# Cache copies of the latent sample attention issued from ScalarE's instruction stream instead of SyncE's

## The chip, the core and the metric

The kernel runs on 1 core of one Trainium2 chip. The core has five engines that run their own instruction streams and meet at semaphores: PE (TensorE, the matmuls; PEld is its weight load), DVE (VectorE), ACT (ScalarE), POOL (GpSimd) and SP (SyncE). Data moves between HBM and the on-chip buffer, or from one place in HBM to another, on 16 DMA engines; an instruction on SP, ACT or POOL starts such a transfer, and a semaphore rises by 16 when it has landed. The metric is the device time of one execution in microseconds (us), lower is better.

## The reference, cut to what matters

The program is one inference step of a two-layer decoder for one prompt of 256 tokens and 8 sample sequences of 8 new tokens each. Layer 0 mixes tokens by multi-head latent attention beside a dilated sliding-window attention. Of the latent attention only the sample part matters here: for each sequence 2048 cached rows (a latent of 256 numbers and a rotated key of 32) are found by a page table, and the scores of 8 heads by 8 tokens are taken against them.

```python
mla_past = cache_mla[i][page_table].reshape(B, past_len, KV_LORA + D_ROPE)
...
s = jnp.einsum('bqhc,bkc->bhqk', q_lat, ckv) + jnp.einsum('bqhr,bkr->bhqk', q_rope, krope)
s = s.astype(jnp.float32) * MLA_SCALE
s = jnp.where((k_pos[None, :] <= q_pos[:, None])[None, None], s, -jnp.inf)
p = jax.nn.softmax(s, axis=-1).astype(ckv.dtype)
return jnp.einsum('bhqk,bkc->bqhc', p, ckv)
```

The sliding-window attention also returns its caches, moved on by the 8 new rows. For the window of 2048 that is

```python
kv_g = jnp.concatenate([prefix, kv_new], axis=1)
new_bufs.append(kv_g[:, -win:])
```

so 2040 old rows of 4 KB go from an input to an output for each sequence, unchanged. Nothing on the chip reads that output.

## The kernel before, in words

The kernel is a chain of stages, each a block in which every engine has its own stream, with a meeting of all engines at its end. The stages around the change are, in order: the latent attention of the prompt, that of the samples (`mla_sample`, which calls the shared `attend_sample` under the name `mls`), a short product with the value weights (`mla_values_stage`), and the large input projection of the window attention (`gemm_stage` under the name `win`, whose weights are the tile `win_w`).

In `attend_sample` the 8 sequences u = 0 to 7 are taken in pairs, the middle pairs in a hardware loop. Two buffers (slots) hold the cached rows, the tile `ms_pages`, 16 pages of 128 rows by 1152 bytes for each sequence. Both the keys and the values are read out of these pages ("shared"), so the pages of u+1 can be loaded only when the products with the values of u-1 are done (semaphore `o_ready`).

- SP, for each u: waits for `o_ready`, starts the 16 page loads of u+1 in four parts of four pages (L1528), starts a 9 KB load of the sequence's own new rows (`ms_rows_new`, L1532), and then, in the kernel before, starts the copies of u (L167).
- PE, for each u: transposes the pages of u+1 in 12 groups as their parts land (L885; three groups to a part), transposes the output of u-1 (L906), makes the scores of u+1 (L898), transposes the probabilities of u (L923), multiplies them with the values of u (L933) and raises `o_ready`.
- ACT, for each u: copies the transposed groups of u+1 out of PSUM (L951), copies the transposed probabilities of u (L975 and L980), and takes the exponential for u+1 (L957), for which it waits for a maximum from DVE.
- DVE takes scores, maxima, sums and outputs; POOL stages the queries.

The copies are those of `copy_of_sequence`: three transfers of 510 rows, from HBM to HBM, for each sequence. They raise the semaphore `swa_copied`, for which only the last block of the program waits. The rest of the cache copies stands in a list that other stages work off from SP (L159); that list is not touched. In the whole kernel before, ACT starts no transfer.

```python
def copy_of_sequence(self, eng, u):
    for r in range(0, COPIED_IN_LOOP * COPY_ROWS, COPY_ROWS):
        dst = self.io["swa_sample2"][0, ds(u, 1), r:r + COPY_ROWS].rearrange("b w c h d -> (b w) (c h d)")
        src = self.io["cache_swa_w2048"][0, ds(u, 1), r + DEC_S:r + DEC_S + COPY_ROWS]
        eng.dma_start(dst, src.rearrange("b w c h d -> (b w) (c h d)")).then_inc(self.copied, 16)
```

In the stage `win`, SP starts the weight chunks of 2 MB (L271), PE multiplies them (L295), and POOL starts the loads of the bias tables (`e_bias_p`, L1348).

Of the kernel before, what the change touches and what calls it, by code (L numbers as in the profile page):

```python
# [59 lines left out]
def wait(eng, sem, n):  # L60

    if not isinstance(n, int) or n > 0:
        eng.wait_ge(sem, n)
# [19 lines left out]
def repeat_ends(eng, n, body):  # L83

    body(0, False)
    if n == 3:
        body(1, False)
    elif n > 3:
        with eng.Fori(1, n - 1) as i:
            body(i, False)  # L90
    body(n - 1, True)
# [698 lines left out]
def attend_sample(k, name, a):  # L790
# [7 lines left out]
    with ExitStack() as ctx:  # L798
# [27 lines left out]
        def bank(first, n, slot, count):  # L826

            return first + (n if count % 2 == 0 else n + slot) % 2

        @block.sync  # L830
        def _(sp):
            def load_keys(u, slot):

                ready = [a["prepare_keys"](sp, u, j) if a.get("prepare_keys") else None for j in range(len(parts))]
                for j in range(len(parts)):


                    if a["shared"]:
                        wait(sp, o_ready, u - 1)
                    elif isinstance(u, int) and u < a["slots"]:  # L840
                        pass
                    else:
                        sp.wait_ge(turned, G * (u - a["slots"]) + sum(parts[:j + 1]))
                    a["load_keys"](sp, u, slot, j, k_landed[slot][j], ready[j])

            def body(i, last):
                for slot in range(2):
                    u = 2 * i + slot
                    if not (last and slot == 1):
                        load_keys(u + 1, 1 - slot)  # L850
                    wait(sp, o_ready, u + 1 - a["slots"])
                    a["load_values"](sp, u, slot, v_landed[slot])
                    if a.get("copy"):
                        a["copy"](sp, u)

            if a.get("setup_loads"):
                a["setup_loads"](sp)
            load_keys(0, 0)
            repeat_ends(sp, PAIRS, body)
            if a.get("ahead"):  # L860
                a["ahead"](sp)
# [83 lines left out]
        @block.scalar  # L945
        def _(act):
            def take_keys(u, slot):
                for g in range(G):
                    act.wait_ge(turned, G * u + g + 1)
                    for dst, src in a["key_copies"](g, k.ps[:, bank(0, g, slot, G), :]):  # L950
                        last = act.activation(dst, src, ACT.Copy)  # L951
                    last.then_inc(kT_ready, 1)

            def exponential(u):
                act.wait_ge(max_ready, u + 1)
                wait(act, p_turned, PG * u)
                act.activation(p[:, :], s[:, :], ACT.Exp, bias=stat[:, 1:2], scale=a["scale"],  # L957
                               accum_out=stat[:, 2:3]).then_inc(exp_done, 1)

            def body(i, last):  # L960
                for slot in range(2):
                    u = 2 * i + slot
                    more = not (last and slot == 1)
                    if more:
                        act.wait_ge(scored, C * (u + 1))
                        take_keys(u + 1, 1 - slot)
                    wait(act, o_ready, u)
                    for g, ks in enumerate(pgroups):
                        act.wait_ge(p_turned, PG * u + g + 1)
                        b = bank(4, g, slot, PG)  # L970
                        full = [kk for kk in ks if blocks[kk][1] == P]
                        if full:
                            nf = len(full)
                            src = k.ps[:, b, 0:nf * P].rearrange("p (a b) -> p a b", a=nf)
                            ins = act.activation(pT[:, full[0]:full[0] + nf, :], src, ACT.Copy)  # L975
                        if len(full) < len(ks):
                            j, nr = len(full), len(ks) - len(full)
                            rows = blocks[ks[j]][1]
                            src = k.ps[0:rows, b, j * P:(j + nr) * P].rearrange("p (a b) -> p a b", a=nr)
                            ins = act.activation(pT[0:rows, ks[j]:ks[j] + nr, :], src, ACT.Copy)  # L980
                        ins.then_inc(pT_ready, 1)
                    if more:
                        exponential(u + 1)

            take_keys(0, 0)
            exponential(0)
            repeat_ends(act, PAIRS, body)

        @block.vector
        def _(dve):  # L990
# [5 lines left out]
            def maxima(u, slot):  # L996
                wait(dve, exp_done, u)
                for c, (c0, n, _) in enumerate(a["chunks"]):
                    dve.wait_ge(scored, C * u + c + 1)
                    dst, src = s[:, c0:c0 + n], k.ps[:, bank(2, c, slot, C), 0:n]  # L1000
                    bias = a["bias"](c0, n)
                    if bias is None:
                        dve.tensor_copy(dst, src).then_inc(s_taken, 1)
                    else:
                        dve.scalar_tensor_tensor(out=dst, in0=src, scalar=a["bias_scale"], in1=bias,
                                                 op0=ALU.mult, op1=ALU.add).then_inc(s_taken, 1)
                dve.wait_ge(s_taken, C * (u + 1))
                chained = Chain(dve, chain, UNIT * u)
                chained(dve.reduce_max(stat[:, 0:1], s[:, :], AX))
                if a["halves"]:  # L1010
                    swapped(chained, slice(4, 5), slice(0, 1))
                    chained(dve.tensor_max(stat[:, 0:1], stat[:, 0:1], stat[:, 4:5]))
                dve.tensor_scalar(out=stat[:, 1:2], in0=stat[:, 0:1], scalar1=-a["scale"], scalar2=None,
                                  op0=ALU.mult).then_inc(max_ready, 1)
# [1490 lines left out]
```

## Time and profile before

| what | us |
|---|---|
| median of 3 runs | 3344.01 |
| lowest and highest of them | 3334.15 and 3353.18 |
| the profiled execution, its own time | 3352.74 |
| its span, first to last instruction | 3350.9 |
| PE busy in the span | 2865.4 |
| DVE busy in the span | 1509.8 |
| ACT busy in the span | 545.6 |

The trace is one execution, and 1.8 us of its time lie outside the span. It is 0.3% above the median of the runs, within their spread. Times in the rows below are microseconds from the start of the span. A row of a timeline gives the start, the duration, the engine, the line of the kernel and the operation, the tile written and the tiles read, how many instructions are merged, and in brackets how long the engine stood idle ahead of it and what ended that.

### The profile page before, as it was taken

The page shows a single profiled execution, that of the slowest core. Times are in us where ns is not written, and L with a number is a line of the kernel's source. Part 1 is how long each engine was busy: PE and PEld are TensorE (multiplying, and loading weights), DVE is VectorE, ACT ScalarE, POOL GpSimd, SP SyncE. Part 2 cuts the span into 40 slices and gives each one's busy share as a digit, 9 for nine tenths or more (in the row PEclk, how much of TensorE's full clock was granted, in tenths as well). Part 3 has the DMA queues.
Part 4 walks back from the last instruction along what each step waited for, and adds up shares of the span by engine and source line. Part 5 has one row for each costly group of instructions (what it writes and reads, how often), then busy time and mean ns, then how long its engine had stood idle before and what let it go on. Part 6 is the DMA issues. An engine that isn't in the chain of part 4 may idle for free. (4 is left out here: it accounts for less than half of the span.)

```text
span 3350.9 us, 45159 instructions
## 1 busy us (share of the span) xinstructions
PE 2865.4 (86%) x17313; PEld 2338.8 (70%) x17313; DVE 1509.8 (45%) x3598; ACT 545.6 (16%) x1380; POOL 607.6 (18%) x642
## 2 busy tenths in 40 slices
PE   5947768877598869999989997978769999989997
PEld 3524433555445458999989996645448999989997
DVE  1411200032121149969955552022328979975553
ACT  1323300144211311111100001001311112100000
POOL 0000040000000002324443330000001324443330
PEclk7768889988799879999999998989889999999998
DMA  3359977889751635989989995222632999989995
GB/s 121 120 169 309 311 215 252 289 239 273 218 187 52 237 127 207 375 300 348 349 334 409 409 399 195 101 90 100 245 131 105 373 347 321 351 321 409 409 409 200
DMA packets 275160, 867.70 MB, mean 259 GB/s; under 512 B 30625, under 2 KB 54210, under 8 KB 272423
## 3 DMA queue, kind: packets, MB, share of 16 engines
q1 hardware_dynamic: 198932, 593.14, 50.8%
q0 software_dynamic: 76032, 271.88, 21.5%
q8 instruction: 130, 2.13, 0.3%
q14 instruction: 66, 0.54, 0.0%
HBM read 846.23 MB, written 109.08 MB: 285 GB/s over the span
## 5 line engine op out<-in xcount | busy, mean ns | idle before, releaser
L2312 PE MATMUL ps<-xT,p0e_uT 128*128 128x192 f32 x2048 | 346.2, 328 | 13.1 <-DMA p0e_uT<-in_peer_uT 7.6
L2312 PE MATMUL ps<-xT,p1e_uT 128*128 128x192 f32 x2048 | 345.8, 328 | 13.0 <-issue 7.5
L2312 PEld LDWEIGHTS ps<-xT,p0e_uT 128*128 128x128 f32 x2048 | 334.4, 191 | 15.9 <-DMA p0e_uT<-in_peer_uT 9.6
L2312 PEld LDWEIGHTS ps<-xT,p1e_uT 128*128 128x128 f32 x2048 | 335.0, 192 | 14.8 <-issue 7.8
L2338 PE MATMUL ps<-p1e_S,p_qT 128*128 128x192 f32 x2048 | 337.0, 327 | 6.1 <-DMA p_qT<-in_peer_v 5.4
L2338 PE MATMUL ps<-p0e_S,p_qT 128*128 128x192 f32 x2048 | 337.2, 327 | 5.8 <-DMA p_qT<-in_peer_v 5.4
L2338 PEld LDWEIGHTS ps<-p1e_S,p_qT 128*128 128x128 f32 x2048 | 332.4, 190 | 10.4 <-DMA p_qT<-in_peer_v 9.3
L2338 PEld LDWEIGHTS ps<-p0e_S,p_qT 128*128 128x128 f32 x2048 | 332.4, 190 | 10.3 <-DMA p_qT<-in_peer_v 9.2
L2116 DVE SCALAR_TENSOR_TENSOR h_tok<-p0e_rows,p0e_dots,h_tok 128x1024 f32<-128x1024 f32 x127 | 163.2, 1285 | 142.8 <-DMA p0e_rows<-in_peer_v,p0e_expert 130.6
L2116 DVE SCALAR_TENSOR_TENSOR h_tok<-p1e_rows,p1e_dots,h_tok 128x1024 f32<-128x1024 f32 x127 | 163.1, 1284 | 141.0 <-DMA p1e_rows<-in_peer_v,p1e_expert 134.8
L2006 POOL DMA_INDIRECT p0e_rows<-in_peer_u,p0e_expert x128 | 152.3, 1190 | 392.4 <-DVE p0e_dots L2105 211.3
L2006 POOL DMA_INDIRECT p1e_rows<-in_peer_u,p1e_expert x128 | 151.8, 1186 | 393.0 <-DVE p1e_dots L2105 211.4
L446 PE MATMUL ps<-xT,nx_w 128*128 128x320 f32 x640 | 172.8, 432 | 0.0
L2006 POOL DMA_INDIRECT p0e_rows<-in_peer_v,p0e_expert x128 | 125.6, 981 | 197.8 <-DVE h_tok L2116 176.4
L2006 POOL DMA_INDIRECT p1e_rows<-in_peer_v,p1e_expert x128 | 125.6, 981 | 195.6 <-DVE h_tok L2116 173.6
L446 PEld LDWEIGHTS ps<-xT,nx_w 128*128 128x128 f32 x640 | 121.6, 190 | 51.6 <-issue 1.4
L2105 DVE CUSTOM_DVE_ANT_0 p1e_rows<-p1e_rows,x_tok 128x1024 f32<-128x1024 f32 x128 | 154.8, 1218 | 2.8 <-DVE p1e_S L2023 1.3
L2105 DVE CUSTOM_DVE_ANT_0 p0e_rows<-p0e_rows,x_tok 128x1024 f32<-128x1024 f32 x128 | 154.8, 1218 | 2.4 <-DVE p0e_S L2029 0.8
L885 PE MATMUL ps<-ident,ms_pages 128*128 128x128 f32 (+1 forms) x384 | 69.0, 335 | 85.5 <-DMA ms_pages<-in_cache_mla 80.6
L443 PE MATMUL ps<-nx_w,m_memT 128*128 128x512 f32 x256 | 115.6, 612 | 19.1 <-DMA nx_w<-in_mem_wk 15.6
L295 PE MATMUL ps<-win_w,xT 128*128 128x512 f32 x192 | 90.8, 635 | 39.0 <-DMA win_w<-in_attn_w_in 39.0
L885 PEld LDWEIGHTS ps<-ident,ms_pages 128*128 128x128 f32 (+1 forms) x384 | 47.3, 152 | 106.6 <-DMA ms_pages<-in_cache_mla 56.8
(456 smaller groups left out, 3596.0 us busy)
## 6 DMA issues: line engine op xcount, KB each, us to landing
p_qT<-in_peer_v SPq DMA_DIRECT2D x256, 512.0 KB
p0e_uT<-in_peer_uT SPq DMA_DIRECT2D x128, 512.0 KB
p1e_uT<-in_peer_uT SPq DMA_DIRECT2D x128, 512.0 KB
out_swa_sample<-in_cache_swa_w SPq DMA_DIRECT2D x32, 2040.0 KB, 18.4
m_cache<-in_cache_mem_kv SPq DMA_DIRECT2D x32, 1024.0 KB, 6.1
ms_pages<-in_cache_mla SPq DMA_DIRECT2D x128, 144.0 KB, 2.7
ss_kcache<-in_cache_swa_w SPq DMA_DIRECT2D x72, 256.0 KB, 13.2
ss_vcache<-in_cache_swa_w SPq DMA_DIRECT2D x72, 256.0 KB
```

Of the source, the lines that this page charges most:

```text
L295: mm = pe.matmul(k.ps[0:rows, 4 * s + j, 0:chunk], aT[:, c, t0:t0 + rows], wv[:, c, :], start=(c == 0), stop=(c == kc - 1))
L443: mm = pe.matmul(k.ps[0:rows, 4 * s + j, 0:chunk], aT[:, c, t0:t0 + rows], wv[:, c, :], start=(c == 0), stop=(c == kc - 1))
L446: mm = pe.matmul(k.ps[:, 4 * s + j, 0:aT.shape[2]], wv[:, c, j * P:(j + 1) * P], aT[:, c, :], start=(c == 0), stop=(c == kc - 1))
L885: mm = pe.transpose(k.ps[0:w, bank(0, g, slot, G), j * P:(j + 1) * P], src(slot), k.ident[:, :])
L2006: pool.indirect_dma_start(out=gr[:, n % NG, :], out_offset=None, in_=io[table].rearrange("l e d -> (l e) d"), in_offset=bass.IndirectOffse ...
L2105: dve.tensor_tensor_reduce(out=gr[:, n % NG, :], in0=gr[:, n % NG, :], in1=k.x[:, 0, :], scale=1.0, scalar=0.0, op0=ALU.mult, op1=ALU.add, ...
L2116: dve.scalar_tensor_tensor(out=acc, in0=gr[:, (HK + n) % NG, :], scalar=dots[:, n:n + 1], in1=acc, op0=ALU.mult, op1=ALU.add).then_inc(row ...
L2312: mm = pe.matmul(k.ps[:, SB[i % len(SB)], 0:TD], ur[:, i % NU, c, :], k.xT[:, c, D0:T], start=(c == 0), stop=(c == KC - 1))
L2338: mm = pe.matmul(k.ps[:, c // 2, c % 2 * TD:(c % 2 + 1) * TD], vr[:, i % NV, c * P:(c + 1) * P], S[:, i, :], start=False, stop=(i == STEPS ...
```

## The change

The call of `copy` leaves the end of SP's body for a sequence and stands at the end of ACT's body for that sequence, behind the exponential of the next one. The transfers themselves, their sizes and their semaphore are the same.

```diff
@@ attend_sample, SP @@
                     wait(sp, o_ready, u + 1 - a["slots"])
                     a["load_values"](sp, u, slot, v_landed[slot])
-                    if a.get("copy"):
-                        a["copy"](sp, u)
-
             if a.get("setup_loads"):
@@ attend_sample, ACT @@
                         ins.then_inc(pT_ready, 1)
                     if more:
                         exponential(u + 1)
+                    if a.get("copy"):
+                        a["copy"](act, u)
```

Only the stage `mls` passes a `copy`; the three other uses of `attend_sample` have none.

## Rows read from the trace of the kernel before

**Rows 1.** The page: the head.

```profile
span 3350.9 us, 45159 instructions
```

**Rows 2.** Windows between ends of value products: length, busy times, PE clock, DMA share, GB/s.

```profile
249.05:276.68 27.63, 21.10 (x163) 13.05 (x162) 5.25 (x15) 9.55 (x17) 0.72 (x4) 0.88 0.96 316
...
389.61:415.57 25.96, 20.05 (x164) 12.17 (x162) 5.25 (x15) 9.53 (x17) 0.00 (x0) 0.93 0.93 296
415.57:427.02 11.45, 8.13 (x80) 6.94 (x78) 1.87 (x7) 1.34 (x3) 0.00 (x0) 0.70 1.10 361
427.02:453.60 26.58, 4.86 (x35) 2.90 (x34) 0.58 (x2) 1.75 (x4) 19.85 (x33) 0.71 0.94 320
```

**Rows 3.** Waits of SP in the stage.

```profile
SPq L1528 <- PE ps L933: 35.7, 6, 8.0
```

**Rows 4.** Timeline of PE: first page transposes of u = 2 to 7, then the tail.

```profile
254.55 6.89 PE L885 MATMUL ps<-ident,ms_pages 128*128 128x128 f32 x32 [5.50 <-DMA ms_pages<-in_cache_mla]
...
281.83 3.33 PE L885 MATMUL ps<-ident,ms_pages 128*128 128x128 f32 x16 [5.14 <-DMA ms_pages<-in_cache_mla]
...
311.39 9.04 PE L885 MATMUL ps<-ident,ms_pages 128*128 128x128 f32 x48 [8.04 <-DMA ms_pages<-in_cache_mla]
...
339.70 6.04 PE L885 MATMUL ps<-ident,ms_pages 128*128 128x128 f32 x32 [5.13 <-DMA ms_pages<-in_cache_mla]
...
367.69 9.46 PE L885 MATMUL ps<-ident,ms_pages 128*128 128x128 f32 x48 [6.76 <-DMA ms_pages<-in_cache_mla]
...
394.17 4.81 PE L885 MATMUL ps<-ident,ms_pages 128*128 128x128 f32 x24 [4.55 <-DMA ms_pages<-in_cache_mla]
...
421.50 5.16 PE L933 MATMUL ps<-ms_pages,mls_pT 128*64 128x128 f32 x64 [1.44 <-DMA ms_rows_new<-out_mla_rows_sample]
...
453.60 30.22 PE L295 MATMUL ps<-win_w,xT 128*128 128x512 f32 x64 [20.59 <-DMA win_w<-in_attn_w_in]
```

**Rows 5.** Timeline of SP: starts of transfers in the stage and after it.

```profile
249.24 8.77 SPq L1528 DMA_DIRECT2D ms_pages<-in_cache_mla  x16
...
258.47 1.81 SPq L167 DMA_DIRECT2D out_swa_sample<-in_cache_swa_w  x3
276.88 9.14 SPq L1528 DMA_DIRECT2D ms_pages<-in_cache_mla  x16
...
398.79 1.87 SPq L167 DMA_DIRECT2D out_swa_sample<-in_cache_swa_w  x3
...
401.62 1.77 SPq L167 DMA_DIRECT2D out_swa_sample<-in_cache_swa_w  x3
433.88 1.16 SPq L271 DMA_DIRECT2D win_w<-in_attn_w_in  x2
```

**Rows 6.** Timeline of ACT: an exponential, and the stage's last instruction.

```profile
272.86 1.16 ACT L957 ACTIVATE mls_p<-mls_s,mls_stat 128x1032 f32<-128x1032 f32 x1 [0.31 <-DVE mls_stat L1013]
...
420.23 0.25 ACT L980 ACTIVATE mls_pT<-ps 8x128 f32<-8x128 f32 x1
```

**Rows 7.** Source L167: starts (ns min/median/max) and times from start to landing.

```profile
L167 SPq DMA_DIRECT2D out_swa_sample<-in_cache_swa_w x24: 509/581/652, 230.8 to 402.8; - x24
...
DMA to landing us min/median/max: 9.7/15.2/36.9
```

**Rows 8.** DMA from 204 to 230: queue's packets, MB, share; then page loads.

```profile
q1 hardware_dynamic: 4013, 4.12, 53.5%
...
ms_pages<-in_cache_mla SPq DMA_DIRECT2D x32, 144.0 KB, 2.7
```

**Rows 9.** DMA from 232 to 248, copies almost alone.

```profile
DMA packets 202, 6.01 MB, mean 375 GB/s; under 512 B 54, under 2 KB 111, under 8 KB 111
...
q1 hardware_dynamic: 202, 6.01, 111.8%
```

**Rows 10.** DMA from 440 to 452: POOL's queue (q0) and SP's (q1) at once.

```profile
q0 software_dynamic: 891, 2.46, 58.0%
q1 hardware_dynamic: 919, 1.86, 43.9%
```

## The prediction

> **What bounds the kernel now.** I read the head of the page first: one execution, span 3350.9 [rows 1], against which the sum is made; its own time of 3352.7 is 9 above the median of the runs, 3344. Then I cut the stage of the latent sample attention at the ends of its value products (u = 0 ends at 249.05, u = 6 at 415.57, u = 7 at 427.02). In the windows between them [rows 2] the reader is to see two things: no engine is full (PE 20 to 21 of 26 to 28 us), while the DMA engines are at 0.93 to 0.96. So the question is what PE waits for. The timeline of PE answers it: each sequence's first page transposes begin after 4.55 to 8.04 us of idle time that a page load ends [rows 4]; the six of u = 2 to 7 make 35.1 us (5.50 + 5.14 + 8.04 + 5.13 + 6.76 + 4.55). These loads cannot come earlier: SP waits for the value products before it may start them [rows 3]; at 276.68 a product ends, at 276.88 the loads start [rows 2, 5]. The six periods from 249.05 to 415.57 are 166.5 us, 27.75 each: 5.85 waiting for pages, 21.9 of transposes, scores, exponential, probabilities and values.
>
> The last thing to see is where the copies lie. SP starts them right behind the page loads (258.47, when the loads began at 249.24) [rows 5], about 18 us before the next page loads. They run while PE computes, the pages while PE waits.
>
> **The change part by part.**
>
> *Removed from SP:* three starts of 0.58 us each [rows 7] for each sequence. SP has idle time behind them, 35.7 us over six waits [rows 3], so this is worth nothing. What matters is that the page loads, the small load of new rows and later the weights of the next stage no longer stand behind copies in SP's queue.
>
> *Added to ACT:* the same three starts, 1.7 us, behind an exponential. That one starts at 272.86 [rows 6], 3.8 us ahead of the value products' end. Behind the starts ACT has nothing to do until PE has transposed new pages, which is later than 5 us after that end; at u = 7 nothing of the stage follows. Hidden, cost 0; only a start that blocks for over 8 us would show. I take it that the copies are started when the exponential starts; if only when it ends (1.16 later [rows 6]), each sequence costs about 1.2 more.
>
> *Moved in time:* this is the price. Let 0 be the end of the value products of u. Before, the copies of u start at about -18; after, at -3.8. The page loads of u+2 start at 0.2 in both. Before, these queue behind the rest of the copies; after, they stand in another queue with nearly all of the copies in flight. How do two queues share an engine? The trace has a stretch with POOL's and SP's queues both full: from 440 to 452, 891 packets of the one and 919 of the other, although the one took 58.0% and the other 43.9% of the time [rows 10]. They take turns packet by packet, not byte by byte. And packets of copies are enormous: from 232 to 248, 202 packets less 111 small ones, 91, carried nearly all of the 6.01 MB [rows 9], 65 KB each; three transfers of 2.09 MB are then 96 packets, 6 on each of 16 engines. A page load of 144 KB is 128 rows, a packet each (4013 packets for 32 pages less a few), 8 on each engine and 128 for 16 pages; one takes 55 ns (53.5% of 16 engines x 26 us, over 4013) [rows 8].
>
> A large packet: 111.8% of 16 engines x 16 us is 286 engine-us, less 111 x 0.055, over 91: 3.1 busy, and 2.8 of wall time since they overlap by 1.118 [rows 9]. The slowest engine from the last two sequences, started together from 398.79: if the longest landing, 36.9, is that of the last start at 402.8 [rows 5, 7], they ended at 439.7; less 2.3 of latency (a page lands after 2.7, of which 8 packets are 0.4 [rows 8]) that is 38.6 us for 12 packets, 3.2 each. A page lies on all engines, so the slowest counts: 3.2, with 2.8 as the other end.
>
> So, by turns: the copies hold the engines for 6 x 3.2 = 19.2 from their start at -3.8. When the pages come, 4.0 us later, 4.75 large packets are left, and about 5 page packets slip in between. The first part, four pages, needs 32 on each engine: 27 are left, 1.5 us. It has landed at -3.8 + 19.2 + 1.5 + 2.3 = 19.2. The later parts follow faster than PE takes them (1.8 us a part, against 9.0 to 9.5 us for 48 transposes in a row [rows 4]). PE's wait is 19.2 instead of 5.85 on average: 6 x 19.2 = 115.2 less 35.1 is +80. Bounds: with 2.8 the wait is 16.8, +66; with 3.2 and the start at the exponential's end it is 20.4, +87. What covers the stall now is the 18 us of computing that is no longer above the copies.
>
> At this place the Trainium skill (DMA: Bandwidth & Descriptors, Queues, rings and completion order) says that an engine goes round its queues by packets, and that such a packet is typically 9 to 17 descriptors. The equal counts of rows 10 agree with turns, and do not show how long one is. With 16 page rows a turn, the first part would land at about 9.9 but the second at 18 and the last at 24.7, and PE would end its transposes 27.0 after the value products instead of 28.4 (19.2 and 9.2): 8 us less over six sequences, by that rule.
>
> *The tail.* For u = 7, PE waits 1.44 for the new rows, a load that stood behind copies in SP's queue [rows 4]; that goes: -1.4, and u = 7 ends 10.0 after u = 6. The copies of u = 6 now start at -3.8 from the end of u = 6, those of u = 7 behind the last copy of ACT, 6.8 ahead of the end of u = 7 [rows 6], while the former still run. Together they hold the engines for 38.6, until 34.8 after u = 6. The weights of the next stage start 6.9 after u = 7 (433.88 - 427.02) [rows 5], so at 16.9: 17.9 us of copies are left, where before 3.5 were (439.7 - 2.3 - 433.88). PE's first matmul there already waits 20.59 for these weights [rows 4]: +14.4, bounds 0 and +15. Nothing behind it gives that back; the stages follow each other in a chain.
>
> Sum: +80 - 1 + 14 = +93. The profiled execution becomes 3446, the median 3437.
>
> **The rivals.**
>
> *Shared evenly (B).* If an engine divides its time rather than its packets, the 7.0 us of page packets on an engine (128 x 0.055) take 14.1; the first part lands at about 6, the last at 0.2 + 14.1 + 2.3 = 16.6, and its 2.3 us of transposes end at 18.9 where now 15.0 (5.85 and 9.2): +3.9 x 6 = +23, with half of the tail's 14 and -1: +29, 3373. For it speaks that rows 10 come from packets of more equal cost; against it, the equal counts.
>
> *The pages pass (C), the other side.* If the page packets are not held by copies of another queue at all, they only gain. Then PE's wait falls to the least one seen, 4.55 [rows 4], 7.8 less over six, the new rows give 1.4, and the weights gain at most the 3.5 of copies ahead of them: -13; if the weights do suffer in full, +5. So 3331 to 3349, no change. It is decided at the point where an engine can serve all page packets of a part in the 2.2 us in which SP starts four of them (9 us for 16 [rows 5]): 32 x 0.055 = 1.8, so it needs four fifths of each engine while the copies wait. Equal counts speak against that. The Trainium skill (same page, Issuing engines are not separate DMA queues) says that starting transfers from several engines only saves the time of starting them; read alone, it means this rival's no change.
>
> *Faster by more than 0.5%,* 17 us: the most that can be found is 13, so only another cause could bring it. *Worse:* ACT or SP blocked on a full queue for long.
>
> **How the numbers follow.** Turns by packets (A) 0.70, at 3437, by its bounds 3409 to 3445 (66 to 87 for the waits, 0 to 15 for the tail, -1). B 0.13, at 3373. C 0.10, at 3331 to 3349. Worse (above 3460) 0.04, faster 0.03. The prediction is A's 3437. The range takes A whole and B, with the spread of the runs (10 us either way): 3365 to 3460. A measurement tells about 0.5% from no change: faster 0.03, the same 0.10 (C), slower 0.87.
>
> **What would show it.** A second hardware queue with the 24 transfers of 2.09 MB, 50 MB; starts of L167 on ACT about 4 us ahead of those of the page loads; PE's waits for `ms_pages` of 17 to 21 us in u = 2 to 7, periods of about 41; DMA share in the stage fallen to about two thirds, idle while PE computes; PE's first wait in `win` about 35. The prediction is wrong if pages land within 10 us beside copies in flight, if ACT starts the copies well ahead of the exponential, or if the weights are not delayed by the copies left over.

## The result, and the profile after

The changed kernel is slower: 3448.61 us (median of 4 runs, 3437.61 to 3454.52) against 3348.60 (4 runs, 3334.15 to 3354.90), a ratio of 1.0307 with a 95% interval from 1.0268 to 1.0346. The forecast was 3437.

The page of the changed kernel first: its head, and the packets, MB and share of the DMA queues. Lines of the stage have moved by one to three: L885 is now L882, L933 is L930, L1528 is L1527.

```profile
span 3435.8 us, 45161 instructions
...
q1 hardware_dynamic: 197780, 543.01, 45.0%
...
q10 hardware_dynamic: 1152, 50.14, 4.4%
```

The new queue q10 is ACT's: 50.14 MB. No engine has over 4 us more to do than before (PE is busy for 2861.7 of the span, before 2865.4); the time is idle time. The windows between the ends of value products (u = 0 at 250.59, u = 1 at 290.38, u = 2 at 333.30, u = 6 at 503.22, u = 7 at 513.23) answer to [rows 2]:

```profile
250.59:290.38 39.79, 20.32 (x162) 12.26 (x162) 5.26 (x15) 9.67 (x17) 0.72 (x4) 0.79 0.59 193
290.38:333.30 42.92, 20.86 (x162) 12.78 (x162) 5.25 (x15) 9.68 (x17) 0.72 (x4) 0.72 0.62 202
...
503.22:513.23 10.01, 7.37 (x78) 6.41 (x78) 1.87 (x7) 1.31 (x3) 0.00 (x0) 0.83 0.97 320
513.23:552.81 39.58, 4.86 (x35) 2.90 (x33) 0.58 (x2) 1.75 (x4) 30.22 (x48) 0.60 0.97 327
```

A sequence now takes 42.1 us ((503.22 - 250.59)/6), where it took 27.75, with the same PE work in it, and the DMA engines are at 0.59 and 0.62 in the two windows shown, instead of 0.93 to 0.96. The timeline of PE shows where the 14 us per sequence lie; these lines answer to [rows 4]:

```profile
268.93 8.92 PE L882 MATMUL ps<-ident,ms_pages 128*128 128x128 f32 x48 [18.34 <-DMA ms_pages<-in_cache_mla]
...
311.41 9.32 PE L882 MATMUL ps<-ident,ms_pages 128*128 128x128 f32 x48 [21.03 <-DMA ms_pages<-in_cache_mla]
...
354.14 8.88 PE L882 MATMUL ps<-ident,ms_pages 128*128 128x128 f32 x48 [20.84 <-DMA ms_pages<-in_cache_mla]
...
395.96 9.47 PE L882 MATMUL ps<-ident,ms_pages 128*128 128x128 f32 x48 [20.47 <-DMA ms_pages<-in_cache_mla]
...
437.99 9.19 PE L882 MATMUL ps<-ident,ms_pages 128*128 128x128 f32 x48 [20.02 <-DMA ms_pages<-in_cache_mla]
...
479.98 4.29 PE L882 MATMUL ps<-ident,ms_pages 128*128 128x128 f32 x20 [20.34 <-DMA ms_pages<-in_cache_mla]
...
507.49 5.38 PE L930 MATMUL ps<-ms_pages,mls_pT 128*64 128x128 f32 x64 [0.36 <-ACT mls_pT L977]
...
552.81 30.70 PE L295 MATMUL ps<-win_w,xT 128*128 128x512 f32 x64 [33.59 <-DMA win_w<-in_attn_w_in]
```

The six waits for pages sum to 121.0 instead of 35.1, +85.9. Without them a period is 42.1 - 20.2 = 21.9, to the tenth what it was before. The wait for the new rows at u = 7 is gone, and its window is 1.4 shorter. The wait for the weights of `win` is 33.59 instead of 20.59, +13.0. With 1.5 that the stage's first product ends later (250.59 against 249.05), the first matmul of `win` comes 99.2 later (552.81 against 453.60): 1.5 + 86.1 (six periods) - 1.4 + 13.0.

The spans differ by 84.9 only, because the two profiled executions are not both at the median of their kernels: after's own time, 3437.61, is the lowest of its four runs, and before's, 3352.74, is near its highest. A second trace of the changed kernel, below, ends 97.7 after the one of before. The sums of this study are therefore taken at the first matmul of `win`, and the totals from the medians.

Did the copies start when they were to? The timeline of ACT around the value product that ends at 333.30, and below it that of SP, which answers to [rows 5]:

```profile
329.46 1.16 ACT L954 ACTIVATE mls_p<-mls_s,mls_stat 128x1032 f32<-128x1032 f32 x1 [0.37 <-DVE mls_stat L1012]
329.67 1.34 ACTq L167 DMA_DIRECT2D out_swa_sample<-in_cache_swa_w  x2
330.53 0.19 ACT L954 ACTIVATION_READ_ACCUMULATOR mls_p<-mls_s,mls_stat 128x1 f32 x1
331.24 0.57 ACTq L167 DMA_DIRECT2D out_swa_sample<-in_cache_swa_w  x1
```

```profile
333.49 22.00 SPq L1527 DMA_DIRECT2D ms_pages<-in_cache_mla  x16
355.67 0.33 SPq L1531 DMA_DIRECT2D ms_rows_new<-out_mla_rows_sample  x1
```

The copies start 0.2 after the exponential starts, while it still runs, and 3.6 ahead of the product's end; the page loads start 0.2 behind that end. The copies are 3.8 us ahead, and that is all it takes. DMA of the changed kernel from 339 to 349, in the middle of the wait that ends at 354.14, shows what the engines do then (packets, MB, share of 16 engines for each queue):

```profile
DMA packets 128, 3.21 MB, mean 321 GB/s; under 512 B 16, under 2 KB 80, under 8 KB 80
...
q10 hardware_dynamic: 64, 3.13, 96.3%
q1 hardware_dynamic: 64, 0.07, 2.8%
```

Each queue has 64 packets, and ACT's takes 96.3% of the time where SP's takes 2.8%. Of the 128 packets 80 are under 2 KB: 64 of SP's, 1.1 KB each, and 16 of ACT's, under 512 B. The other 48 of ACT's carry the 3.13 MB, 65 KB each; they are 3 to an engine in these 10 us, and 96.3% of 16 engines x 10 us makes 3.2 us for each. This is the turn of one packet from each queue that [rows 10] had shown with packets of like cost, here with packets 57 times apart in size (65,280 and 1,152 bytes).

### The profile page after: what moved, and what is told of

The parts are those of the page before. It is cut to its first block and busy times, and to the rows that moved or that the text cites. A ratio compares the mean times of both kernels' runs of the same rounds, so it can differ in the third digit from the quotient of the medians.

```text
span 3435.8 us, 45161 instructions
## 1 busy us (share of the span) xinstructions
PE 2861.7 (83%) x17313; PEld 2337.8 (68%) x17313; DVE 1509.8 (44%) x3598; ACT 547.1 (16%) x1380; POOL 610.8 (18%) x642
## 3 DMA queue, kind: packets, MB, share of 16 engines
q10 hardware_dynamic: 1152, 50.14, 4.4%
## 5 line engine op out<-in xcount | busy, mean ns | idle before, releaser
L2311 PEld LDWEIGHTS ps<-xT,p1e_uT 128*128 128x128 f32 x2048 | 334.0, 191 | 11.4 <-DMA p1e_uT<-in_peer_uT 10.0
L882 PE MATMUL ps<-ident,ms_pages 128*128 128x128 f32 (+1 forms) x384 | 70.1, 336 | 169.6 <-DMA ms_pages<-in_cache_mla 166.3
L882 PEld LDWEIGHTS ps<-ident,ms_pages 128*128 128x128 f32 (+1 forms) x384 | 47.6, 153 | 191.6 <-issue 86.4
```

Of the source, the lines that this page charges most:

```text
L882: mm = pe.transpose(k.ps[0:w, bank(0, g, slot, G), j * P:(j + 1) * P], src(slot), k.ident[:, :])
L2311: mm = pe.matmul(k.ps[:, SB[i % len(SB)], 0:TD], ur[:, i % NU, c, :], k.xT[:, c, D0:T], start=(c == 0), stop=(c == KC - 1))
```

## The experiments

Each ran beside the kernel before on the same chip; a ratio is to that. The two explanations that they are to tell apart are the turns (T): what matters is when the large copy packets enter the engines against the page loads; and the queue (Q): what matters is that the copies are on ACT's queue instead of SP's.

**The same queue of ACT, an earlier start.** The changed kernel, with ACT's call behind its work on the transposed pages instead of behind the exponential:

```diff
                         take_keys(u + 1, 1 - slot)
+                    if a.get("copy"):
+                        a["copy"](act, u)
                     wait(act, o_ready, u)
...
                         exponential(u + 1)
-                    if a.get("copy"):
-                        a["copy"](act, u)
```

> The copies stay on ScalarE, but start right behind the last PSUM copy of the page transposes, about 12.5 us ahead of the end of the value products instead of 3.8. Theory T (the time of the start and the turns by packets cost, not the queue): the copies hold the engines until 12.5 - 19.2 = 6.7 us after that end, the first page part lands at about 10.6 instead of 20.2, so 4.8 us a sequence over the kernel before, and about 5 us of copies more are left over ahead of the next stage's weights: about 3380. Rival Q (a second hardware queue, or starts on ScalarE, cost as such, whenever they come): PE's waits stay at about 20, about 3449.

Measured: 3382.38 (4 runs) against 3342.78 (13 runs), ratio 1.0127 (1.0066 to 1.0187). The timeline of PE of this kernel, its first wait of the six and the weights:

```profile
258.67 5.16 PE L882 MATMUL ps<-ident,ms_pages 128*128 128x128 f32 x24 [11.33 <-DMA ms_pages<-in_cache_mla]
...
489.53 30.63 PE L295 MATMUL ps<-win_w,xT 128*128 128x512 f32 x64 [26.58 <-DMA win_w<-in_attn_w_in]
```

The six waits are 11.33, 11.66, 11.22, 11.22, 9.99 and 11.67. In its trace the copies start at 268.00 and the next page loads at 280.68, 12.7 later instead of 3.8: 8.9 us of head start more, 9.0 us of wait less (20.2 to 11.2). The queue is the same. T, and not Q.

**The queue of SP, a late start.** The kernel before, with the copies of u - 1 started by SP right ahead of the page loads of u + 1:

```diff
                     u = 2 * i + slot
+                    if a.get("copy") and not (isinstance(u, int) and u == 0):
+                        wait(sp, o_ready, u)
+                        a["copy"](sp, u - 1)
                     if not (last and slot == 1):
...
                     a["load_values"](sp, u, slot, v_landed[slot])
-                    if a.get("copy"):
-                        a["copy"](sp, u)
...
             repeat_ends(sp, PAIRS, body)
+            if a.get("copy"):
+                a["copy"](sp, DEC_B - 1)
```

> The copies are back on SyncE's queue, but of sequence u-1 and right ahead of the page loads of u+1, so at the end of the value products. Theory T: the same collision in one queue, now first come first served: the first part lands after 19.2 of copies at about 23 us, +17.6 a sequence, and the last new rows and the next stage's weights stand behind copies as well: about 3470, slower than the changed kernel. Rival Q (the queue is what costs): no second queue, so about the time of the kernel before, 3349.

Measured: 3455.50 (4 runs) against the same 3342.78, ratio 1.0348 (1.0285 to 1.0412). The timeline of PE: the first of the six waits, and the new rows at u = 7.

```profile
271.48 5.14 PE L888 MATMUL ps<-ident,ms_pages 128*128 128x128 f32 x24 [23.74 <-DMA ms_pages<-in_cache_mla]
...
545.60 5.41 PE L936 MATMUL ps<-ms_pages,mls_pT 128*64 128x128 f32 x64 [17.60 <-DMA ms_rows_new<-out_mla_rows_sample]
```

The other five are 24.79, 23.87, 24.18, 23.66 and 24.22. With not one copy on ACT's queue the kernel is as slow as with all of them there. In one queue the pages wait for all six large packets of an engine: the trace's packet records of one sequence have copies from 249.19 to 269.23, and the first page packet at 267.74. The queue of its own does not cause the wait.

The edit does one thing more. SP's 16 reads of the page table, which used to run while SP waited, now run behind the copies' starts (249.7 to 258.9), so the page loads start 11.4 us after the products' end instead of 0.2. Added to the 4.19 to 4.91 of the kernel without copies below, that alone would make waits of 15 to 16 (an estimate from these rows); the copies in the same queue make them 24, so of the 18 us that a wait grew only the last 8 are certain to be theirs. Page loads started at 0.2 would have stood behind the same copies, but this was not tried. The time is also 15 under the expected 3470; the cause of that is open.

**Small packets.** The changed kernel, with each copy cut in its `c` dimension, so that the 510 rows of 4 KB become 510 rows of 2 KB with gaps, twice:

```diff
         for r in range(0, COPIED_IN_LOOP * COPY_ROWS, COPY_ROWS):
+            for c in range(2):
+                dst = ...swa_sample2"][0, ds(u, 1), r:r + COPY_ROWS, c].rearrange("b w h d -> (b w) (h d)")
...
+                eng.dma_start(dst, src.rearrange("b w h d -> (b w) (h d)")).then_inc(self.copied, 16)
```

> The changed kernel with each copy cut into two of 2 KB rows a whole row apart, so that a packet is 2 KB and not 65 KB; the same bytes, six starts instead of three. Theory T (turns packet by packet): a turn costs a page packet about 0.1 us instead of 3.2, so the first part lands at about 7.6 us, the last at about 23; PE's first wait falls from 20 to about 8, the transposes are drawn out to about 20 us, and with the weights of the next stage earlier too the time is about 3414. Rival B (engines share their time evenly whatever the packet, or HBM is the limit): packets change nothing, waits of 20 and 3449.

Measured: 3426.21 (4 runs), ratio 1.0242 (1.0165 to 1.0319), 12 more than expected; the intervals of this kernel and of the change overlap, so that the total fell is not shown. The timeline of PE in one sequence and at the weights, and DMA from 330 to 346:

```profile
298.21 2.83 PE L883 MATMUL ps<-ident,ms_pages 128*128 128x128 f32 x12 [10.54 <-DMA ms_pages<-in_cache_mla]
302.42 2.84 PE L883 MATMUL ps<-ident,ms_pages 128*128 128x128 f32 x12 [1.38 <-DMA ms_pages<-in_cache_mla]
306.81 2.84 PE L883 MATMUL ps<-ident,ms_pages 128*128 128x128 f32 x12 [1.55 <-DMA ms_pages<-in_cache_mla]
...
531.54 29.40 PE L296 MATMUL ps<-win_w,xT 128*128 128x512 f32 x64 [15.31 <-DMA win_w<-in_attn_w_in]
```

```profile
q10 hardware_dynamic: 1987, 3.95, 64.0%
q1 hardware_dynamic: 2044, 2.10, 38.9%
```

The counts are equal again (1987 and 2044), now with 64.0% of the time for the copies. The first wait halves, from 20 to 10.3 to 11.0, so it is set by the size of the packets that the pages alternate with. The rest is not won: every later part of the pages comes late too, PE stops three times more in one sequence, and the bytes of the copies are still moved while PE wants pages.

A cost of about the 12 us over the expectation, which had it at nothing, stands in the trace at the end of the stage. The timelines of ACT and of PE:

```profile
489.24 18.95 ACTq L168 DMA_DIRECT2D out_swa_sample<-in_cache_swa_w  x6
...
508.98 7.25 PE L1268 MATMUL ps<-e_olatT,e_wuv 128*64 128x320 f32 x32 [12.43 <-PEq L185]
```

The last six starts blocked ACT until 508.19, where the value products had ended at 495.76. The stage can't end before ACT does, so PE waited 12.43 for the next one, where in the kernel before and in the changed kernel it waited 0.65.

**No copies.** The kernel before without the 24 copies; that part of the moved cache is not written.

> The kernel before without the 24 copies of this stage (that part of one output is not written). Theory T: with nothing to collide with, PE's wait is the least one seen, about 4.6 us each time, the new rows and the weights gain 1.4 and 3.5: about 12 us faster than the kernel before, 3336. A theory in which the copies cost the kernel before as much as their 20 us each of DMA time would say over 100 us faster.

Measured: 3328.33 (10 runs), ratio 0.9961 (0.9926 to 0.9996). PE's six waits are 4.91, 4.50, 4.23, 4.36, 4.19 and 4.66, 26.9 in sum where they were 35.1, and the wait for the weights is 11.80 where it was 20.59. So in the kernel before the copies cost 13 us in all by the runs (0.0039 x 3343; 1 to 25 by the interval), and 18.4 by the waits of the two traces (35.1 - 26.9 = 8.2 for the pages, 1.4 for the new rows, 20.59 - 11.80 = 8.8 for the weights). A better place for them can win about that much. The 50 MB are nearly free where they were, and cost 100 more where they went.

**One half each.** The last pair of sequences alone from ACT, the rest from SP as before; then the complement.

```diff
-                    if a.get("copy"):
+                    if a.get("copy") and not last:
                         a["copy"](sp, u)
...
                         exponential(u + 1)
+                    if a.get("copy") and last:
+                        a["copy"](act, u)
```

> The change for the last two sequences alone (u = 6 and 7): their copies start late on ScalarE, those of u = 0 to 5 stay on SyncE. No page load meets the late copies. Theory T: PE's waits for pages stay at 4.5 to 8 us, the wait of 1.4 for the last new rows goes, and the wait for the next stage's weights grows from 20.6 by 13: about 12 us (0.35%) slower than the kernel before, 3355. Rival: the weights' wait of the changed kernel comes from the stage being late as a whole, not from these copies: no change.

> The change for u = 0 to 5 alone: their copies start late on ScalarE, those of u = 6 and 7 on SyncE behind the last page loads. Theory T: PE's six waits for pages are those of the changed kernel, about 20 each, +86 together; the copies of u = 6 and 7 start right behind the last page loads and are done about when the stage ends, so the wait for the weights stays near that of the kernel before: about 84 us slower than the kernel before, 3427; with the last pair's 12 it makes up the whole change. Rival: the two parts don't add up, this one alone costs the whole 100.

Measured: the last pair alone 3353.84 (12 runs) against 3341.17 (17 runs), 1.0042 (1.0021 to 1.0064), +14 by the ratio and +13 by the medians; all but the last pair 3423.84 (6 runs), 1.0230 (1.0196 to 1.0265), +77 and +83. The weights' wait, in the timeline of PE of the one and then of the other:

```profile
469.04 30.39 PE L295 MATMUL ps<-win_w,xT 128*128 128x512 f32 x64 [35.03 <-DMA win_w<-in_attn_w_in]
```

```profile
537.93 29.20 PE L295 MATMUL ps<-win_w,xT 128*128 128x512 f32 x64 [18.25 <-DMA win_w<-in_attn_w_in]
```

With the last pair alone, the page waits stay as in [rows 4] (5.12 to 7.54) and only the weights come 14 later; with the others, the page waits are 18.42 to 20.75 and the weights come a little earlier than before. The two terms are separate places and nearly add up: by the ratios 14 + 77 = 91, where the whole change has 95 and 103 in its two comparisons, and by the medians 13 + 83 = 95, where it has 97 and 100. From the first page transposes to the first matmul of `win`, where before took 244.27, the traces give +15.3 and +81.3, sum 96.6, against +98.8 for the whole change.

**The last pair ahead of the stage.** As the copies cost the kernel before 8.8 us at the weights, those of its last two sequences were tried elsewhere: on ACT at the end of the prompt's latent attention, in packets of 2 KB.

```diff
+        if u == 2 * MLA_H - 1:
+            for b in (DEC_B - 2, DEC_B - 1):
+                self.k.copy_ahead(act, b)
...
-                    if a.get("copy"):
+                    if a.get("copy") and not last:
                         a["copy"](sp, u)
```

> The kernel before with the copies of u = 6 and 7 moved ahead of the stage: started from ScalarE behind the last unit of the prompt's latent attention, where the DMA engines are at 0.1 to 0.4, and in 2 KB packets, so that by turns the few loads of that time wait little. Theory T: the weights of the next stage find the queue empty (PE's wait falls from 20.6 to the 12 of the kernel without copies) and the 1.4 for the new rows goes; the small loads ahead of the stage cost 1 to 3: about 7 us faster than the kernel before, at the edge of what can be told. Rival: the 45 us of copies in that place delay the first pages as the late ones delayed the others: 10 or more slower.

Measured: 3373.77 (8 runs) against 3347.24 (13 runs), ratio 1.0079 (1.0049 to 1.0109): slower, and the gain that I expected missed. The timelines of ACT, SP and PE of this kernel:

```profile
163.44 54.66 ACTq L175 DMA_DIRECT2D out_swa_sample<-in_cache_swa_w  x12
```

```profile
157.62 25.98 SPq L1317 DMA_DIRECT2D scratch_bias_rep<-scratch_bias_by_dist  x3
219.00 0.24 SPq L1521 DMA_DIRECT2D ms_table<-in_page_table  x1
```

```profile
241.38 5.32 PE L893 MATMUL ps<-ident,ms_pages 128*128 128x128 f32 x24 [76.35 <-DMA ms_pages<-in_cache_mla]
...
478.35 2.07 PE L303 MATMUL ps<-win_w,xT 128*128 128x512 f32 x2 [11.76 <-DMA win_w<-in_attn_w_in]
```

The tail gave its 8.8 us (11.76 instead of 20.59). But the stage starts 32 later: PE's first transposes come at 241.38 instead of 209.33, since the load of the page table starts at 219.00 and not at 175.17. What holds it is ACT. Its twelve starts of copies took 54.66 us, 5.26 in the median and 10.82 at most, where the shortest took 0.83; they end at 218.10, and the page table's load is the first of the next stage, which waits for all engines. SP's spreads of the bias table took longer too, 25.98 instead of 15.98, but they were over at 183.60, and all other work of that stage at 165.6. So it is neither of the two things that were expected: the starts blocked ACT, as they did with the small packets above.

**The change again,** unaltered, for its size.

> The changed kernel once more, on the chip of the run beside it, for its interval and a second trace: PE's six waits for pages within 1 of 20, the wait for the weights about 33, +100 over the kernel before in the timed runs. If the stretch behind the stage loses 15 us again, as in the first trace, that gain belongs to the change; if not, it is the spread between executions.

Measured: 3444.28 (6 runs), ratio 1.0283 (1.0246 to 1.0320), +97. Its six waits are 21.01, 20.02, 18.95, 21.47, 18.82 and 20.24, sum 120.5, its wait for the weights 35.86; the two traces agree on the stage. The stretch behind the first matmul of `win`, 2897.3 in the trace of before and 14.3 shorter in the first trace of the change, is 7.4 shorter in this one. It is 20.4 shorter in the kernel without copies and 1.7 shorter with the earlier start on ACT, so it varies between executions, and no gain of the change is shown in it.

## Why the prediction held, and which steps missed

- *What bounds the kernel* was right: the chain of page load, transposes and values. With the copies gone the waits for pages fall by 8 us over six sequences only; with the copies late they rise by 86.
- *ACT's starts cost nothing* held. They begin when the exponential begins, as was chosen, 3.55 to 3.82 ahead of the products' end (forecast 3.8) in five of the six sequences whose copies meet page loads and 5.34 in the first, and none took longer than 1.33. It held for these large packets: in packets of 2 KB, six starts blocked ACT for 18.95 us and twelve for 54.66.
- *SP's starts are worth nothing* held in the sum, but the step overlooked something. The starts of the page loads themselves stall: sixteen take 22.0 us instead of 9 [rows 5]. It cost nothing here, by luck of place: the last start is over at 355.5, 1.4 after PE began 48 transposes, and these ran without a break. A blocked SP stood in the forecast only among the cases above 3460.
- *Turns packet by packet* is shown, by the 64 to 64 packets at 96.3% and 2.8% and by the small packets. That the queue itself is not the cause is shown by the first experiment, and by the second within what its later page loads leave. Rival B had 6 us of wait for the first part, C 4.55; both are out. The Trainium skill (DMA: Bandwidth & Descriptors, Queues, rings and completion order) says that an engine drains a whole packet, typically 9 to 17 descriptors, before it turns to the next queue. The trace agrees with the turns; sixteen page rows to a turn would have landed the first part at 9.9 by the prediction's working, and it came at 20.2 with 64 packets against 64, so here the turn was one page row. The Trainium skill's other sentence (same page, Issuing engines are not separate DMA queues), that starting from several engines saves only starting time, is about what can be saved, and nothing was saved here. The step from it to no change, which rival C took, is what failed: the 100 us come from the order of the packets.
- *Six waits, +80*: mis-sized, +85.9 measured. The term that was short is the hold of the six large packets, forecast at 6 x 3.2 = 19.2. In the packet records of the changed kernel they take 19.96 to 21.70 from the first one's start to the last one's end, 20.5 on average. The page loads beside them are not the reason: in the kernel before it was 19.92 to 21.74, 20.4 on average. So the term could have been read there, and 3.2 was too short for the slowest engine. With 20.5, and 3.9 for the mean head start, the forecast's sum is -3.9 + 20.5 + 1.5 + 2.3 = 20.4, and the mean measured is 20.2.
- *The tail*: the new rows -1.4, as forecast; the weights +13.0 instead of +14.4 (15.3 in the trace of the second run of the change, 14.4 with the last pair alone). Nothing behind gives it back by the runs (+13 to +14 for the last pair alone). Both ends of the difference were short, and this cancelled: by the packet records 5.5 us of copies were left when the weights started before (forecast 3.5) and 19.6 after (17.9).
- *The most that can be found is 13*, of the rivals C and faster, was too low. It let the weights gain at most the 3.5 us of copies ahead of them; without copies their wait fell by 8.8. Why by more than the 5.5 left was not found out.
- *The sum*: +93 forecast; +99 at the first matmul of `win`, +100 and +97 by the medians of the two comparisons. This is at the upper end of the forecast's own bounds for the turns (+65 to +101); the median itself, 3448.61, lies 4 above them (3409 to 3445), since the kernel before came out 4.6 higher than the 3344 it was counted from. 1.5 of the +99 is the later end of the first value products, which the forecast had at nothing, and whose cause is open. The DMA share fell to 0.59 and 0.62 (forecast two thirds), and the periods rose to 42.1 (forecast 41).

## What to carry to other kernels

A transfer that nobody waits for is not free of order: before it is moved to another engine's queue, ask which loads its packets will stand beside, and look at the size of its packets, since the two queues here alternated by packets and not by bytes. The contiguous copy from HBM to HBM went in 65 KB packets of over 3 us each here, so it belongs where a stretch of computing lies right behind its start, at once behind the loads of the stage and not ahead of the next ones. Cutting it into small packets is no free way out: here their starts blocked the engine that made them, and with it the end of its stage. Removing the copies altogether is a quick way to learn how much a better place can win; here it was 0.4%.

## What the runs showed that I had not expected

- The start of a load can stall beside a competing queue. Source L1527 of the changed kernel (ns min/median/max), and the timeline of SP from 333 to 337.2 and from 337 to 338:

```profile
L1527 SPq DMA_DIRECT2D ms_pages<-in_cache_mla x128: 332/333/10800, 205.9 to 480.7; - x128
```

```profile
333.49 3.96 SPq L1527 DMA_DIRECT2D ms_pages<-in_cache_mla  x8
...
337.11 11.12 SPq L1527 DMA_DIRECT2D ms_pages<-in_cache_mla  x2
```

  Eight starts are done by 337.45, 0.5 us each; the ninth, just behind them, is done at 348.23 (337.11 + 11.12): 10.8 us, where the median start takes 0.33. The other seven follow by 355.49, 1.0 each. Eight loads of 128 rows are 64 packets to an engine; that this number is the limit was not tried.
- PE's granted clock falls in the waits, and the longer waits cost nothing more by it that the trace shows. In the windows of the changed kernel it is 0.50 (the 1.2 GHz level) from 338 to 350, when PE has nothing, and 1.00 (2.4 GHz) from 359 to 371, when it is nearly full:

```profile
338.00:350.00 12.00, 0.00 (x0) 0.00 (x0) 0.00 (x0) 0.00 (x0) 0.00 (x0) 0.50 0.86 279
...
359.00:371.00 12.00, 11.36 (x71) 5.22 (x70) 3.00 (x6) 5.06 (x9) 0.72 (x4) 1.00 0.00 0
```

  The first transposes behind a wait run at the lower level, after a wait of 20.84 (0.50 from 354.14 to 357) as after one of 8.04 in the kernel before (0.50 from 311.39 to 314). So the 48 transposes in a row took 8.88 to 9.47 us behind the long waits, as they did behind short ones (9.04 and 9.46 [rows 4]).
